# A two-layer hybrid decoder step in fp32 with three-pass products: squares beside the last matmuls, gating by tile, moved modulation slots, split output projections and a new opening

### What does this kernel compute?

```python
for li in range(DEPTH):                                   # DEPTH = 2, even layer then odd layer
    mod = (silu(c) @ ada_w[li] + ada_b[li]).reshape(B, 9, 1, D_MODEL)   # shift, scale, gate x 3
    h = rms(x, norm_g[li, 0]) * (1 + mod[:, 1]) + mod[:, 0]
    x = x + 0.5 * mod[:, 2] * swiglu(h, ffn_w_in[li, 0], ffn_w_out[li, 0])
    h = rms(x, norm_g[li, 1]) * (1 + mod[:, 4]) + mod[:, 3]
    # even: stick-breaking and gated-linear heads; odd: compressed / selected / window attention
    out, st = even_mixer(h, ...) if li % 2 == 0 else odd_mixer(h, ...)   # each ends in  o @ w_out
    x = x + mod[:, 5] * out
    h = rms(x, norm_g[li, 2]) * (1 + mod[:, 7]) + mod[:, 6]
    x = x + 0.5 * mod[:, 8] * swiglu(h, ffn_w_in[li, 1], ffn_w_out[li, 1])
# odd_mixer, compressed branch: the cached rows of 64 pages, K and V, go through a small network
#   hid = b1 + sum_m seg[:, m:m+nb] @ w1s[m];  gelu(hid) @ w2 + b2
# and its bias is rel_table[rel_bucket(distance)]
```

### Which lines change?

- Squares: the feed-forward and output stages square each pair of tiles of `X` as soon as it is gated, and sum them, so that the next stage begins with the logarithm.
- The last two tiles of a stage are gated one at a time, each after its own products.
- Modulation slots: the plan of each stage and the order in which the slots are fetched are new. Of layer 1's 18 slots, 12 stay in the second feed-forward (two of them ahead of its first product), and 2, 2, 1 and 1 stand ahead of the first product in the even projection, the third feed-forward, the odd projection and the fourth feed-forward.
- Output projections: weights and heads' outputs are split and three fp32r products are taken.
- Opening: `w1` and the cache are split in chunks, three fp32r products each; the table `bias_prompt` (16 matmul pairs, 16 evictions, 4 stores) is gone, and the odd stage reads its rows from `bias_rows` by 32 DMAs instead of 2; the squares, the norm and both parts of `H` of the first feed-forward are made inside the opening.

```diff
+ADA_IN = {(0, 0): (2, 10), (0, 1): (2, 10), (1, 0): (ADA_LATE[0], 0), (1, 1): (ADA_LATE[2], 0)}
+ADA_FROM = {(0, 0): (0, ADA_FIRST), (0, 1): (1, ADA_EVEN), (1, 0): (1, ADA_EVEN + 12),
+            (1, 1): (1, ADA_SLOTS - ADA_LATE[2])}
...
+        def pair_square(act, pair):
+            act.wait_ge(gate_ready.sem, gate_ready.at(3 * pair + 3))
+            nc.scalar.activation(H[:, 2 * pair:2 * pair + 2, :], X[:, 2 * pair:2 * pair + 2, :], ACT.Square)\
+                .then_inc(squared.sem, 1)
+
+        def last_squares(act):
+            for m in range(2):
+                act.wait_ge(gate_ready.sem, gate_ready.at(9 + 2 * (m + 1)))
+                nc.scalar.activation(H[:, 6 + m, :], X[:, 6 + m, :], ACT.Square).then_inc(squared.sem, 1)
+
+        def pair_sum(dve, pair):
+            dve.wait_ge(squared.sem, squared.at(pair + 1))
+            if pair == 2:
+                dve.wait_ge(tiles_summed.sem, tiles_summed.at(1))
+            nc.vector.tensor_tensor(H[:, 0:2, :], H[:, 0:2, :], H[:, 2 * pair:2 * pair + 2, :], ALU.add)\
+                .then_inc(tiles_summed.sem, 1)
+
+        def sum_pe(pe):
+            pe.wait_ge(gate_ready.sem, gate_ready.at(6))
+            pe.wait_ge(tiles_summed.sem, tiles_summed.at(2))
+            for n, k in enumerate((0, 1, 6, 7)):
+                if k >= 6:
+                    pe.wait_ge(squared.sem, squared.at(k - 2))
+                mm = nc.tensor.matmul(PS[:, NORM_BANK, 0:NT], ones[:], H[:, k, :], start=(n == 0), stop=(n == 3))
+            mm.then_inc(summed.sem, 1)
+
+        def sums_close():
...
+        def add_gated_tile(dve, layer, i, m, bank):
+
+            mod, k = mods[layer], 6 + m
+            nc.vector.scalar_tensor_tensor(out=X[:, k, 0:NPR], in0=PS[:, bank, 0:NPR], scalar=mod[:, i, k, 0:1],
+                                           in1=X[:, k, 0:NPR], op0=ALU.mult, op1=ALU.add).then_inc(gate_ready.sem, 1)
+            gate = mod[:, i, k, 1:NSEQ]
+            gate = bass.AP(gate.tensor, gate.offset, [list(x) for x in gate.ap] + [[0, LS]])
+            rows = gated_rows[:, 1, m, :]
+            if m == 0:
+                dve.wait_ge(gate_ready.sem, gate_ready.at(6))
+            nc.vector.tensor_tensor(rows.rearrange("p (b l) -> p b l", l=LS),
+                                    PS[:, bank, NPR:NT].rearrange("p (b l) -> p b l", l=LS), gate, ALU.mult)\
+                .then_inc(pair_read.sem, 1)
+            dve.wait_ge(pair_read.sem, pair_read.at(4 + m))
+            part = X[:, k, NPR:NT]
+            nc.vector.tensor_tensor(part, part, rows, ALU.add).then_inc(gate_ready.sem, 1)
...
+                    if not last:
+                        sum_pe(pe)
...
+                    for p in range(PIECES):
+                        pe.wait_ge(high_done.sem, high_done.at(p + 1))
+                        order = [(a, m) for a in range(3) for m in range(2)] if p < PIECES - 1 else \
+                            [(a, m) for m in range(2) for a in range(3)]
+                        for a, m in order:
+                            w, x = ((0, 0), (0, 1), (1, 0))[a]
+                            if a == 2:
+                                pe.wait_ge(low_done.sem, low_done.at(p + 1))
                             for k in range(KT):
-                                mm = nc.tensor.matmul(PS[:, 4 * half + m, 0:NT], ring[:, r, k, m * P:(m + 1) * P],
-                                                      OT[:, k, :], start=(k == 0), stop=(k == KT - 1))
-                        mm.then_inc(slot_done.sem, 1)
+                                if p == m == 0 and a < 2:
+                                    done = (h_ready, h_low)[a]
+                                    pe.wait_ge(done.sem, done.at(k // 2 + 1))
+                                mm = nc.tensor.matmul(PS[:, 2 * p + m, 0:NT], Ws[w][:, p % 2, k, m, :], Os[x][:, k, :],
+                                                      start=(a == k == 0), stop=(a == 2 and k == KT - 1))
+                            if p == PIECES - 1 and (a, m) == (2, 0):
+                                mm.then_inc(tile_done.sem, 1)
+                        mm.then_inc(unit_done.sem, 1)
+                    sum_pe(pe)
+
+                @block.scalar
+                def _(act):
+                    for p in range(PIECES):
+                        at = n0 + p // 2
+                        act.wait_ge(landed[at % RING].sem, 16 * (at // RING + 1))
+                        if p >= 2:
+                            act.wait_ge(unit_done.sem, unit_done.at(p - 1))
+                        piece_high(act, Ws, p % 2, columns(p))
+                    norm_table()
+                    for p in range(PIECES - 1):
+                        pair_square(act, p)
+                    last_squares(act)
 
                 @block.vector
                 def _(dve):
                     step = Chain(dve, dve_step)
-                    for half in range(2):
-                        dve.wait_ge(slot_done.sem, slot_done.at(half + 1))
-                        for pair in (2 * half, 2 * half + 1):
...
-                    for h in range(16):
-                        if h >= BANKS:
-                            pe.wait_ge(act_step.sem, act_step.at(h - BANKS + 3))
-                        nc.tensor.matmul(PS[:, 3 + h % BANKS, 0:NDIST_P], relb[:, h, :],
-                                         one_hot[:, DIST_HI - 255:DIST_HI - 255 + NDIST_P], start=True, stop=True)\
-                            .then_inc(turned.sem, 1)
...
+                    def chunk(q):
+
+                        m, c = q // CHUNKS, q % CHUNKS
+                        i = m % 2
+                        if c == 0 and m >= 2:
+                            pe.wait_ge(keep_ready.sem, keep_ready.at(m - 1))
+                        for n, (w, x) in enumerate(((0, 0), (1, 0), (0, 1))):
+                            if n == 0:
+                                if m < 2 and c == 0:
+                                    pe.wait_ge(w1_high.sem, w1_high.at(i + 1))
+                                pe.wait_ge(high_done.sem, high_done.at(q + 1))
+                            if n == 1 and m < 2 and c == 0:
+                                pe.wait_ge(w1_low.sem, w1_low.at(i + 1))
+                            if n == 2:
+                                pe.wait_ge(low_done.sem, low_done.at(q + 1))
+                            for half in range(2):
+                                for a in range(2):
+                                    mm = nc.tensor.matmul(PS[:, 2 * i + half, :], w1s[w][:, i, half, 2 * c + a, :],
+                                                          Cs[x][:, q % 2, a, :],
+                                                          start=(c == 0 and n == 0 and a == 0),
+                                                          stop=(c == CHUNKS - 1 and n == 2 and a == 1))
+                        mm.then_inc(unit_done.sem, 1)
+
...
+                            if (m, c) in ADA_AT:
+                                a = ADA_AT[m, c]
+                                if a == 0:
+                                    pe.wait_ge(act_step.sem, act_step.at(1))
+                                    pe.wait_ge(pool_step.sem, pool_step.at(8))
+                                ada_products(pe, n0, 0, a, a, TURN_BANK)
+                            if (m, c) == (5, 1):
+                                ada_turn(pe, ADA_FIRST - 1, TURN_BANK)
+                            if (m, c) == (5, 3):
+                                pe.wait_ge(ada_read.sem, ada_read.at(ADA_FIRST))
+                                norm_pe(pe)
+                    second(BLOCKS - 1)
 
...
+                            if (m, c) == (5, 0):
+                                act.wait_ge(loads.sem, loads.at(48))
+                                squares(act)
+                            if (m, c) == (5, 3):
+                                norm_table()
+                                norm_deviation(act, FIRST_NORM_BANK, 1)
+                            if (m, c) == (6, 1):
+                                high_samples(act, Hs)
+                            if (m, c) == (6, 2):
+                                high_tiles(act, 0, 0, Hs, range(0, 4))
+                            if (m, c) == (6, 3):
+                                high_tiles(act, 0, 0, Hs, range(4, KT))
+                    gelu(BLOCKS - 1)
...
+                            if (m, c) == (6, 0):
+                                norm_samples(dve, 0, 0, step)
+                            if (m, c) == (6, 1):
+                                norm_centre(0, 0, range(0, 4))
+                            if (m, c) == (6, 2):
+                                norm_centre(0, 0, range(4, KT))
+                            if (m, c) == (6, 3):
+                                low_samples(dve, Hs)
+                                low_tiles(dve, 0, 0, Hs, range(0, 2))
+                            if (m, c) == (7, 0):
+                                low_tiles(dve, 0, 0, Hs, range(2, 5))
```

(67 more changed lines are left out.)

616 lines of the change are left out of this document (403 added, 213 removed).

### What does the profiler show before the change?

One profiled execution on the slowest core, in us unless ns is written; L12 is line 12 of the kernel. 1 busy time (PEld: TensorE's weight loads), 2 busy tenths in 40 slices (PEclk: granted clock), 3 DMA queues, 4 the chain that ended last, 5 costly groups with the idle time before them and its releaser, 6 DMA issues. The chain is left out here.

```text
span 2064.5 us, 34136 instructions
## 1 busy us (share of the span) xinstructions
PE 1787.2 (87%) x13840; PEld 1546.2 (75%) x13840; DVE 774.6 (38%) x1047; ACT 648.0 (31%) x1006; POOL 117.0 (6%) x241
## 2 busy tenths in 40 slices
PE   8995999989954477799997999979879677879998
PEld 4454999979933355699997999979756444679998
DVE  0003434343242242443335444453134355164443
ACT  2003333234222110433323333243454233043322
POOL 2310000000013200000000000000000122000000
PEclk9997999999967658899998999989767778989999
DMA  9674666533349502766663434443351256234430
GB/s 357 226 257 184 244 244 244 200 128 123 130 148 341 209 1 75 289 268 247 244 267 141 163 129 157 163 157 132 116 190 43 72 172 187 73 123 163 150 137 26
DMA packets 71608, 357.20 MB, mean 173 GB/s; under 512 B 11921, under 2 KB 35361, under 8 KB 55234
## 3 DMA queue, kind: packets, MB, share of 16 engines
q1 hardware_dynamic: 60226, 321.79, 41.7%
q0 software_dynamic: 11264, 33.76, 5.1%
HBM read 344.69 MB, written 19.08 MB: 176 GB/s over the span
## 5 line engine op out<-in xcount | busy, mean ns | idle before, releaser
L348 DVE TENSOR_TENSOR sb_Wlow<-sb_ring,sb_Whigh 128x2048 fp32r<-128x2048 f32 x136 | 311.6, 2292 | 291.7 <-ACT sb_Whigh L345 291.7
L345 ACT ACTIVATE sb_Whigh<-sb_ring 128x2048 fp32r<-128x2048 f32 x136 | 259.3, 1908 | 195.7 <-PE PS L439 195.7
L439 PE MATMUL PS<-sb_Hhigh,sb_Whigh 128*128 128x320 f32 x1344 | 226.4, 310 | 0.0
L439 PE MATMUL PS<-sb_Hlow,sb_Whigh 128*128 128x320 f32 x1344 | 224.4, 309 | 0.0
L439 PE MATMUL PS<-sb_Hhigh,sb_Wlow 128*128 128x320 f32 x1344 | 224.4, 309 | 0.0
L439 PEld LDWEIGHTS PS<-sb_Hhigh,sb_Whigh 128*128 128x128 f32 x1344 | 203.1, 188 | 4.0 <-issue 4.0
L439 PEld LDWEIGHTS PS<-sb_Hhigh,sb_Wlow 128*128 128x128 f32 x1344 | 204.0, 188 | 0.0
L439 PEld LDWEIGHTS PS<-sb_Hlow,sb_Whigh 128*128 128x128 f32 x1344 | 204.0, 188 | 0.0
L529 ACT ACTIVATE sb_S<-PS 128x320 f32<-128x320 f32 x88 | 38.5, 437 | 440.9 <-PE PS L439 413.7
L572 DVE TENSOR_TENSOR sb_S<-sb_S,PS 128x320 f32<-128x320 f32 x88 | 42.9, 487 | 277.3 <-ACT sb_S L529 277.3
L439 PE MATMUL PS<-sb_Ghigh,sb_Whigh 128*128 128x320 f32 x704 | 119.2, 310 | 0.0
(11 more groups left out here) (423 smaller groups left out, 2164.3 us busy)
## 6 DMA issues: line engine op xcount, KB each, us to landing
sb_ring<-w_slots SPq DMA_DIRECT2D x119, 2048.0 KB, 8.0
sb_s_K<-sb_kT SPq DMA_DIRECT2D x32, 256.0 KB, 5.7
sb_s_K<-sb_kT POOLq DMA_DIRECT2D x32, 256.0 KB, 5.5
sb_s_V<-sb_v SPq DMA_DIRECT2D x32, 256.0 KB
sb_s_V<-sb_v POOLq DMA_DIRECT2D x32, 256.0 KB, 5.5
sb_KS<-slc_kT SPq DMA_DIRECT2D x64, 128.0 KB, 2.1
sb_C<-cmp_k POOLq DMA_DIRECT2D x32, 128.0 KB, 3.7
sb_C<-cmp_k SPq DMA_DIRECT2D x32, 128.0 KB, 3.3
```

What stands on the lines that cost most here:

```text
L345: nc.scalar.activation(Ws[0][:, b], columns, ACT.Copy).then_inc(high_done.sem, 1)
L348: nc.vector.tensor_tensor(Ws[1][:, b], columns, Ws[0][:, b], ALU.subtract).then_inc(low_done.sem, 1)
L439: mm = nc.tensor.matmul(to, Ws[w][:, b, q % KT, i, :], ins[x][:, q, :], start=(first and a == 0 and q == tiles[0]), stop=(last and a == 2 ...
```

### How fast was the old version?

| what | value |
|---|---|
| median of three runs | 2054.51 us |
| the profiled execution's own time | 2066.08 us |
| its span (first to last instruction) | 2064.5 us |
| mean granted TensorE clock | 0.898 of full speed |
| TensorE busy (matmul) | 1787.2 us, 87% |
| weight loads | 1546.2 us, 75% (beside the matmuls) |
| VectorE busy | 774.6 us, 38% |
| ScalarE busy | 648.0 us, 31% |
| moved by DMA | 357.20 MB, mean 173 GB/s |

### What was predicted before the run?

The prediction took TensorE to bound the kernel wherever the change acts. Opening 55 us, five norms 30, modulation slots 8, output projections 7 and clock 10 summed to 110 us saved, thus 1945 us, range 1910 to 1985 us.

### What happened to the run time?

The kernel now needs 3.9% less time.

The changed kernel takes 1976.59 us (median of 4 runs, 1973.98 to 1979.06) against 2057.49 us for the kernel before (4 runs): a ratio of 0.9609, 95% interval 0.9574 to 0.9644, or 81 us less. The profiled execution took 1977.11 us where that of before took 2066.08 us.

The account below looks back on a forecast made before the run.

Parts of the forecast that it names:

- The opening saves 55 us: Opening: cheaper chunk products, no prompt's bias products and the first feed-forward's norm under the chunks, together 55 us saved.
- 13 were counted: Start of the opening: the prompt's bias products, 20.6 us, go; 8 us given back as the first chunk waits.
- 17 were counted: Opening's chunks: 256 fp32 instructions costing 114.1 us become 384 fp32r ones at 97 us, 17 us less.
- 25 were counted: First feed-forward's norm moves under the chunks; TensorE was busy about 17 of the 40 us around it; 25 us saved.
- An fp32r product of 512 columns adds 250 ns, 97 us in all: Opening's chunks: estimated from 140 ns at 256 columns and about 167 ns at 320, for 384 products.
- The five other norms save 30 us: Five later stage ends: squares and sums leave the path, about 5 us each plus 1 us of slow first products.
- The 8 us of waiting at each place: Norms: the wait for the sum, 47.9 us over six places, taken as 8 us each.
- Four fewer modulation slots outside the gaps, 8 us: Gaps at the five later norms: eight modulation slots of 2 us stand there where four did, saving 8 us.
- the split output projections, 7 us: Output projections: from 71.6 us to 384 fp32r products at 64 us, saving 7 us.
- A higher granted clock gives 10 us, a guess: Products after the idle stretches: shorter idling should raise TensorE's granted clock, saving 10 us.
- The way to the other side: Opening and projections: ScalarE and VectorE fall behind, the ring runs dry, about 2080 us; slower by over 1% 0.01.

### Why was the prediction nearly right, and which step failed?

The prediction was 1945 us in a range of 1910 to 1985 us; the changed kernel took 1976.6 us, 81 us less than before where 110 had been summed. **The main cause of the gain is that TensorE no longer stands through the norms and starts the cache's products earlier: with the squares of five norms put back to the next stage's start the kernel took 30.5 us more, and the opening ended 48.5 us earlier in the trace. The main cause of the shortfall is a part of the change to which the sum gave no term: the prompt's bias, loaded by 32 DMAs of 8 partitions instead of two of 128. With two DMAs the kernel took 1949.1 us, 27 us less and 4 us from the prediction** (it takes the bias of another token, so it shows the cost and is no replacement). That these 4 us are so few is in part luck: the opening was counted 6.5 us too high and the 10 us of the clock hardly came, and gains that had no term, below, made up for it. Of the gains only those of the norms were put back by runs of their own; the other terms are read from the two traces.

- *The opening saves 55 us.* It saved 48.5 us. The first chunk's products started at 16.3 instead of 31.1 us, 14.8 us (13 were counted: 20.6 of bias products less 8 of waiting). The chunks, first to last, took 118.9 instead of 130.7 us, 11.8 (17 were counted). From there to the feed-forward's first product it took 11.7 instead of 33.6 us, 21.9 (25 were counted); 15.1 of these are the norm beside the chunks, by the run with that norm moved behind them.
- *An fp32r product of 512 columns adds 250 ns, 97 us in all.* Right: the 384 products took 95.9 us of TensorE's time, 18.2 less than before. What was missing is what stands between them: one more modulation slot (2 us), the sum over partitions and two waits for ScalarE's high parts, 5.0 us, where 2.0 us of waiting for the cache stood before. In front of the second of these waits ScalarE had waited 6.1 us for cache rows; the DMA engines were full from 20 to 120 us (share 1.01, 380 GB/s).
- *The five other norms save 30 us.* Right, by the run with the squares put back: 30.5 us. The 8 us of waiting at each place, which did not enter the sum, was an average that the opening raised: 13.5 of the 47.9 us stood there, and the other five places had 6.9 us each.
- *Four fewer modulation slots outside the gaps, 8 us, and the split output projections, 7 us.* The projections' products fell by 10.8 us, but their first one now waits 10.4 and 2.8 us, in the two stages, for the first weights' high part; before, it waited 8.5 and 0.9 us: about 7 us in all, as counted. At the start of the second feed-forward, where four of the slots had stood, more was gained than was counted: from the last output product to the first product it took 27.4 us before, when ScalarE and VectorE split the first weights only after the slots, and 8.3 us with two slots and the split ahead. With the squares put back it was 14.0 us, so 5.7 us of the difference are the squares and 13.4 us the rest.
- *A higher granted clock gives 10 us, a guess.* On the mean it rose from 0.898 to 0.904 between the two traces, and the executions on record lie at 0.898 to 0.908 before and 0.904 to 0.911 after. In the even prompt attention it rose (0.68 to 0.82) and that stretch lost 5.1 us; in the odd one it fell from 0.76 to 0.65.
- *What failed: the 32 bias DMAs had no term.* VectorE waited 21.1 us for them, and TensorE's 576 matmuls of that attention cost 122.2 us at the low clock where they cost 98.7 us with two DMAs. Both overlap in part: the stretch took 153.0 us, against 123.7 with two DMAs and 129.6 before.
- *The way to the other side, ScalarE and VectorE falling behind TensorE,* showed only in the waits above: 5.0 us between the chunks and 3.8 us more ahead of the projections.

The slowness of these DMAs has two parts. They are issued one after another: 32 of them took 13.5 us of SyncE's queue, two took 0.9 us. And the transfers are slow in the form with 8 partitions: 74 to 134 GB/s in windows of about 5 us, all traffic counted, where 354 were moved with the two DMAs, and the last landed 16.6 us after the last issue. With ScalarE's queue issuing half of them, VectorE waited 58.6 us and the kernel took 2009.2 us. The Trainium skill, "SBUF — State Buffer", section "Door 1: The DMA port swizzle", says that a DMA's bandwidth depends on how many of 16 ports its partitions reach; by its table eight neighbouring partitions reach two. The slow rate agrees with that in direction; no run here shows the ports. Each of these DMAs also reads eight rows of the table per head where the two read one; no run parts the two. But 32 DMAs of 64 partitions were hardly better, 1973.1 us: there the issue, 20.9 us, was the limit.

The larger share is the clock. When 32 DMAs of 64 partitions were issued by two queues, VectorE waited only 2.4 us longer than with two DMAs, and the stretch still took 146.4 instead of 123.7 us, at a granted clock of 0.50 (the lower of the two levels) for some 90 us, in the last 70 of which TensorE was busy for 67. A late bias alone need not bring that: with two DMAs issued 10 us late the clock rose, in the one execution that was traced, and the stretch grew by 10.1 us. With two DMAs that came 3 us late it rose and fell again, and the stretch grew by 12.4 us. The clock also differs between executions of one kernel: on the mean of each it was 0.917 to 0.921 with two DMAs, 0.909 to 0.919 with two DMAs 10 us late, and 0.904 to 0.911 in the changed kernel. What holds it low stays open.

Also open: the even projection and heads took 11.2 us less without a change of their own products. Of that, 5.1 us is the even prompt attention at the higher clock, and 4.6 us a shorter wait for the first cached keys (6.0 us before, 1.4 after); why both came was not followed further.

### What carries over to other kernels?

A chain of small operations between two dense stages is worth its whole length when half of it can run beside the last matmuls: here 6 us at each of five places, and 15 us where all of a norm moved (9.5 us of the kernel's time). When a change removes a large table and builds it from a smaller one, price the new access pattern too: the same 2 MB in the same 1 KB packets cost 27 us more by 32 DMAs than by two. And where groups of products take turns, take their merged busy time: the sum of the three groups, 108.8 us, made a price look missed that 95.9 us shows to be right.

### What did the runs show of the hardware that was not expected?

- DMAs of 8 partitions issued from two queues landed later than from one: the last load was there 68 us after the start instead of 30 us, with two cache copies of 4 MB beside it on the other queue. The Trainium skill, "DMA: Bandwidth & Descriptors", section "Rules for kernel authors", says that spreading DMAs over issuing engines saves issue time only, not bandwidth. The trace agrees that nothing was gained; here the kernel also took 32.6 us more, and whether the second queue or the copies beside it cost that is not parted.
- The granted clock can stay at 0.50 while TensorE is busy 38.65 of 40 us with small matmuls, and be 0.91 in the same window of another kernel; one stretch of 576 matmuls took 98.6 to 122.2 us of TensorE's time for that reason.
- Issuing one DMA took SyncE 0.42 us on average for 8 partitions and 0.65 us for 64 partitions, and 0.47 us for 128 partitions with 4 or 12 heads each, 16 times the bytes: in these runs the count of DMAs, far more than their bytes, sets the issue time.
